# Splitting fourteen of sixteen blocks of the contraction instead of twelve, with fused choices and one buffer fewer for the second table

## The diff under test

Fourteen instead of twelve of the sixteen blocks of the contraction are split (`FULL_K`), in the queries and in the chunks of the first table. So each chunk has seven instead of six split halves, and two instead of four blocks go through the full fp32 matmul. The fourth place for gathered rows held the memory that the low parts of those blocks now need; it moves to `work[:, 0:D]`, which is in use by the queries and keys until these are stored, so the first 36 rows go through three places. That memory was the fifth of six places of the second table, which now has five. In the choices, pairs of operations of VectorE on the two halves (conversion, comparison, multiplication, sum) become one operation of twice the size each.

```diff
-FULL_K = 12
+FULL_K = 14
+THREE = 36
-def split_count(c, e):
-    return Q_HALVES + 6 * c + min(e, 6)
-V_PLACES = 6
+def split_u(c, e):
+    return Q_HALVES + 7 * c + min(e, 7)
+def split_v(c, e):
+    return Q_HALVES + 7 * CHUNKS + 6 * c + min(e, 6)
+V_PLACES = 5
...
 def place_of(r):
-    return r % 4
+    return r % 3 if r < THREE else (r - THREE - 1) % 4
...
-        gslot = [ring[:, 0, :], ring[:, 1, :], rows[:, 1, :], big[:, (KT + FULL_K) * SEQ:2 * KT * SEQ]]
-        late_slot = gslot
-        v_raw = wslot + [work[:, 0:D], big[:, 6 * D:7 * D]]
+        gslot = [ring[:, 0, :], ring[:, 1, :], rows[:, 1, :], work[:, 0:D]]
+        late_slot = [gslot[3], gslot[0], gslot[1], gslot[2]]
+        v_raw = wslot + [big[:, 6 * D:7 * D]]
...
 # ScalarE: the high parts
-                    act.wait_ge(halves_done, H_STREAM + n - (7 if slot in (2, 3) else 3))
+                    first_table = isinstance(n, int) and n < Q_HALVES + 8 * CHUNKS + 8
+                    act.wait_ge(halves_done, H_STREAM + n - (7 if slot == 3 or slot == 2 and not first_table else 3))
-                used = HALF // 2 if half and isinstance(n, int) and n < Q_HALVES else HALF
+                used = 6 * P if half and isinstance(n, int) and n < Q_HALVES else HALF
...
-                if x < Q_HALVES or x % 8 < 6:
+                if x < Q_HALVES or x % 8 < (7 if x < Q_HALVES + 8 * CHUNKS else 6):
                     high(x, x % 8, 16 * (U_PQ // NW + x // 8 + 1))
...
 # GpSimd: the gathered rows
-                if r >= NG:
-                    pool.wait_ge(row_used, r - NG + 1)
+                if r == THREE:
+                    for n in range(2):
+                        pool.wait_ge(key_stored[n], 16 * HEADS)
+                elif r >= 3:
+                    pool.wait_ge(row_used, r - 2 if r < THREE else r - 3)
...
 # VectorE: the choices
-                    dve.tensor_copy(i1f, i1)
-                    dve.tensor_copy(i2f, i2)
+                    dve.tensor_copy(topk[:, 80:112], topk[:, 32:64].bitcast(U32))
...
-                    dve.tensor_copy(c1f, c1)
-                    dve.tensor_copy(c2f, c2)
+                    dve.tensor_copy(c12f, topk[:, 128:160].bitcast(U32))
...
-                    dve.tensor_tensor(pick1, over_j(c1f), over_k(iota[:, :]), ALU.is_equal)
-                    dve.tensor_tensor(pick2, over_j(c2f), over_k(iota[:, :]), ALU.is_equal)
+                    both = pick.rearrange("p (k j) -> p k j", j=K)
+                    dve.tensor_tensor(both, c12f.rearrange("p (k a) -> p k a", a=1).broadcast_to([P, 2 * K, K]),
+                                      iota[:, :].rearrange("p (a j) -> p a j", a=1).broadcast_to([P, 2 * K, K]),
+                                      ALU.is_equal)
...
-                    dve.tensor_tensor(pick1, pick1, over_k(i1f), ALU.mult)
-                    dve.tensor_tensor(pick2, pick2, over_k(i2f), ALU.mult)
+                    each = pick.rearrange("p (s k j) -> p s k j", s=2, j=K)
+                    dve.tensor_tensor(each, each, topk[:, 80:112].rearrange("p (s a j) -> p s a j", s=2, a=1
+                                                                            ).broadcast_to([P, 2, K, K]), ALU.mult)
...
-                    dve.tensor_reduce(e1, pick1, AX.X, ALU.add)
-                    dve.tensor_reduce(e2, pick2, AX.X, ALU.add)
+                    dve.tensor_reduce(topk[:, 192:224], pick.rearrange("p (k j) -> p k j", j=K), AX.X, ALU.add)
...
 # TensorE: the chunks of the first table
-                        if q < 3:
-                            pe.wait_ge(halves_split, H_STREAM + split_count(c, 2 * q + half) + 1)
-                        elif half == 0:
-                            pe.wait_ge(w_landed[q], 16 * (U_PEER // NW + c + 1))
+                        if 2 * q + half < 7:
+                            pe.wait_ge(halves_split, H_STREAM + split_u(c, 2 * q + half) + 1)
...
-                                if q == 3:
+                                if kt >= FULL_K:
```

More of the change, by code:

```diff
@@ L205, in build @@
         src_full = big[:, FULL_K * SEQ:KT * SEQ].rearrange("p (k t) -> p k t", t=SEQ)
-        gslot = [ring[:, 0, :], ring[:, 1, :], rows[:, 1, :], big[:, (KT + FULL_K) * SEQ:2 * KT * SEQ]]
-        late_slot = gslot
-        v_raw = wslot + [work[:, 0:D], big[:, 6 * D:7 * D]]
+        gslot = [ring[:, 0, :], ring[:, 1, :], rows[:, 1, :], work[:, 0:D]]
+        late_slot = [gslot[3], gslot[0], gslot[1], gslot[2]]
+        v_raw = wslot + [big[:, 6 * D:7 * D]]
         v_low = [lo4[:, n, :, :] for n in range(NW)] + [
-            nc.alloc_sbuf_tensor_at("lo_work", [P, 2, HALF], F32R, offset=work_at)[:, :, :],
             nc.alloc_sbuf_tensor_at("lo_big", [P, 2, HALF], F32R, offset=big_at + 4 * 6 * D)[:, :, :]]
@@ L219, in choosing @@
         def choosing(flat):
-            return (flat[:, 512:768], flat[:, 768:1024], flat[:, 1024:1280],
-                    flat[:, 1280:1536].rearrange("p (k j) -> p k j", j=K),
-                    flat[:, 1536:1792].rearrange("p (k j) -> p k j", j=K))
+            return flat[:, 512:768], flat[:, 768:1024], flat[:, 1024:1280], flat[:, 1280:1792]
         spare = work[:, 2 * D:2 * D + 2 * BANK]
@@ L251, in build @@
         c1f, c2f, e1, e2 = (topk[:, 160 + 16 * n:176 + 16 * n] for n in range(4))
+        c12f = topk[:, 160:192]
         less, expo = topk[:, 224:240], topk[:, 240:256]
@@ L271, in build @@
         w_landed = [sem(f"w_landed{n}") for n in range(NW)]
-        v_landed = w_landed + [sem("v_landed4"), sem("v_landed5")]
+        v_landed = w_landed + [sem("v_landed4")]
         consts_landed = sem("consts_landed")
@@ L1012, in stream_low @@
                 if x < Q_HALVES:
-                    low(x, x % 8, HALF // 2 if x % 2 else HALF)
-                elif x % 8 < 6:
-                    low(split_count((x - Q_HALVES) // 8, x % 8), x % 8)
+                    low(x, x % 8, 6 * P if x % 2 else HALF)
+                elif x < Q_HALVES + 8 * CHUNKS and x % 8 < 7:
+                    low(split_u((x - Q_HALVES) // 8, x % 8), x % 8)
+                elif x >= Q_HALVES + 8 * CHUNKS and x % 8 < 6:
+                    low(split_v((x - Q_HALVES) // 8 - CHUNKS, x % 8), x % 8)
             for k in range(KT):
@@ L1044, in choose @@
                 cp = late_cp if late_stage else s_cp[par]
-                s_low, cand, cand_low, pick1, pick2 = choosing(late if late_stage else temps)
+                s_low, cand, cand_low, pick = choosing(late if late_stage else temps)
                 halves = ((v1, i1, cp[:, 0:NKEYS], s_low[:, 0:NKEYS]),
@@ L1271, in low_v @@
                 u, half = 4 * c + e // 2, e % 2
-                dve.wait_ge(hi_done, split_count(CHUNKS + c, e) + 1)
+                dve.wait_ge(hi_done, split_v(c, e) + 1)
                 dve.tensor_tensor(v_low[u % V_PLACES][:, half, :], v_raw[u % V_PLACES][:, half * HALF:(half + 1) * HALF],
@@ L1578, in chunk_outputs @@
                         if m < 3:
-                            pe.wait_ge(halves_split, H_STREAM + split_count(CHUNKS + c, 2 * m + half) + 1)
+                            pe.wait_ge(halves_split, H_STREAM + split_v(c, 2 * m + half) + 1)
                         elif half == 0:
```

## The computation

```python
# x: 512 tokens x 2048; a mixing block (retention + RG-LRU) comes first, unchanged here
def block(xb):                                     # 128 tokens at a time
    q = (xb @ w_pq).reshape(128, 8, 2, 128)        # queries
    s1 = einsum('thd,hnd->thn', q[:, :, 0], sub_keys[:, 0])
    s2 = einsum('thd,hnd->thn', q[:, :, 1], sub_keys[:, 1])
    v1, i1 = lax.top_k(s1, 16)
    v2, i2 = lax.top_k(s2, 16)
    cand = (v1[..., :, None] + v2[..., None, :]).reshape(128, 8, 256)
    vs, ci = lax.top_k(cand, 16)
    e1 = take_along_axis(i1, ci // 16, -1)
    e2 = take_along_axis(i2, ci % 16, -1)
    expert = e1 * 128 + e2                         # 16384 experts
    gates = softmax(vs)
    act = gelu(einsum('thkd,td->thk', peer_u[expert], xb))      # first table
    return einsum('thk,thkd->td', gates * act, peer_v[expert])  # second table
```

## The kernel as it stood

| what | value |
|---|---|
| median of three runs | 3012.17 us |
| the profiled execution's own time / its span | 3014.72 / 3012.9 us |
| PE busy | 2876.7 us (95%) |
| DVE busy | 2117.4 us (70%) |
| POOL busy | 1716.2 us (57%) |
| ACT busy | 717.4 us (24%) |
| mean DMA rate over the span | 286 GB/s |
| mean granted TensorE clock | 0.984 |

### Its profile

The page is one execution under the profiler, slowest core; times in us unless marked ns, Lnnn a source line. Parts: engine busy times, 40 slices in busy tenths (PEclk is TensorE's granted clock), DMA queues, the critical chain, the costliest instruction groups (busy, mean ns, idle before and its releaser), DMA issues.

```text
span 3012.9 us, 34909 instructions
## 1 busy us (share of the span) xinstructions
PE 2876.7 (95%) x12704; PEld 2308.5 (77%) x12704; DVE 2117.4 (70%) x3009; ACT 717.4 (24%) x1016; POOL 1716.2 (57%) x1029
## 2 busy tenths in 40 slices
PE   7999999999899999999999999999998999999996
PEld 6887777778767888888888888888865766676664
DVE  6006754530368788888888888888668987788778
ACT  1003320010122233222223222223232322232221
POOL 5666654546314376888888888888244333333331
PEclk9999999999999999999999999999999999999998
DMA  5222273242249999999999999999999999999995
GB/s 218 85 97 100 92 248 129 74 165 96 70 146 375 359 352 326 350 354 342 331 337 344 356 349 340 346 344 340 368 344 369 400 375 376 381 396 369 386 396 218
DMA packets 199733, 861.70 MB, mean 286 GB/s; under 512 B 56785, under 2 KB 86609, under 8 KB 106705
## 3 DMA queue, kind: packets, MB, share of 16 engines
q0 software_dynamic: 96256, 402.90, 36.5%
q1 hardware_dynamic: 64368, 400.58, 35.0%
q10 hardware_dynamic: 39008, 57.03, 5.2%
HBM read 809.97 MB, written 50.46 MB: 286 GB/s over the span
## 4 chain that ended last, share of the span: by engine, by line
PE 46%; POOL 18%; issue 13%; DVE 10%; DVEq 5%; DMA 4%; ACTq 2%; ACT 1%; POOLq 0%; SPq 0%
POOL gate_d L717 11%; PE psum L1592 4%; PE psum L1365 3%; PE psum L1367 3%; PE psum L1366 3%; POOL ring L697 3%; PE psum L1345 3%; PE psum L1346 3%; PE psum L1347 3%; PE psum L1594 3%; PE psum L1595 3%; PE psum L1596 3%; DMA work<-products,work 2%; DVE vg L1164 2%; PE psum L1550 2%
## 5 line engine op out<-in xcount | busy, mean ns | idle before, releaser
L717 POOL DMA_INDIRECT gate_d<-work x256 | 547.8, 2140 | 79.6 <-issue 77.7
L1557 PE MATMUL psum<-src_high,hi 128*128 128x384 f32 x1536 | 526.1, 343 | 17.0 <-DVE lo L1008 16.9
L1559 PE MATMUL psum<-src_high,lo 128*128 128x384 f32 x1536 | 514.5, 335 | 0.0
L1558 PE MATMUL psum<-src_low,hi 128*128 128x384 f32 x1536 | 514.4, 335 | 0.0
L545 ACT ACTIVATE hi<-ring 128x1024 fp32r<-128x1024 f32 x230 | 229.8, 1024 | 832.3 <-PE psum L1559 506.6
L697 POOL DMA_INDIRECT ring<-peer_v,work x128 | 177.1, 1383 | 316.3 <-DVE vg L1164 240.9
L1594 PE MATMUL psum<-hi,ab_high 128*128 128x512 f32 x768 | 319.4, 416 | 38.9 <-DVE lo L1273 29.2
L1550 PE MATMUL psum<-big,ring 128*128 128x384 f32 x1024 | 335.4, 486 | 0.0
L684 POOL TENSOR_TENSOR w_low<-ring,w_high 128x1024 fp32r<-128x1024 f32 x128 | 316.1, 2470 | 18.8 <-issue 0.2
L682 POOL TENSOR_SCALAR w_high<-ring 128x1024 fp32r<-128x1024 f32 x128 | 138.0, 1078 | 324.6 <-PE psum L1347 170.3
L1008 DVE TENSOR_TENSOR lo<-ring,hi 128x1024 fp32r<-128x1024 f32 x230 | 272.9, 1189 | 53.9 <-ACT hi L545 40.4
(11 more groups left out here) (265 smaller groups left out, 5316.5 us busy)
## 6 DMA issues: line engine op xcount, KB each, us to landing
ring<-u_units SPq DMA_DIRECT2D x128, 1024.0 KB, 7.0
ring<-peer_v SPq DMA_DIRECT2D x86, 1024.0 KB, 9.2
ring<-w_units SPq DMA_DIRECT2D x79, 1024.0 KB, 4.8
work<-peer_v SPq DMA_DIRECT2D x21, 1024.0 KB, 9.4
big<-peer_v SPq DMA_DIRECT2D x21, 1024.0 KB, 9.5
gate_d<-big ACTq DMA_DIRECT2D x16, 1024.0 KB, 14.2
products<-mid ACTq DMA_DIRECT2D x32, 512.0 KB
big<-gate_d SPq DMA_DIRECT2D x24, 512.0 KB, 9.3
```

The costliest lines, as they stand in the source:

```text
L717: pool.indirect_dma_start(gate_d, bass.IndirectOffsetOnAxis(st_s[side][:, j:j + 1], 0), val_s[side][:, j:j + 1], None, compute_op=ALU.add) ...
L1557: pe.matmul(dst, wh, src_high[:, kt, P:SEQ], start=(kt == 0), stop=False)
L1558: pe.matmul(dst, wh, src_low[:, kt, P:SEQ], start=False, stop=False)
L1559: mm = pe.matmul(dst, wl, src_high[:, kt, P:SEQ], start=False, stop=False)
```

## Expected

The prediction took TensorE to set the pace in the chunks, bounding the gain at 41 us; with 17 us for new waits on low parts and 3 for the second table, 3012 - 41 + 17 + 3 = 2991 us, within 2967 to 3020.

## Measured

The kernel needs nearly the same time, 0.29% more.

| | before | after |
|---|---|---|
| median of twelve runs | 3013.61 us (3005.54 to 3017.69) | 3022.86 us (3008.58 to 3030.25) |
| ratio, 95% interval | | 1.0029 (1.0015 to 1.0042) |
| the profiled execution's own time / its span | 3014.72 / 3012.9 us | 3030.25 / 3028.4 us |
| PE, DVE, POOL, ACT busy | 95, 70, 57, 24% | 94, 71, 57, 25% |

The change makes the kernel slower by 0.3%. The profiled execution after is the longest of its twelve, so the two traces differ by 15.5 us where the medians differ by 9.3 us.

A forecast was written before the change was run, and what follows sets the result against it.

The forecast's parts named there:

- TensorE sets the pace: Chunks of the first table: TensorE paces them, a chunk takes 35.28 us, with PE busy for 200.00 of 200 us or little less.
- The tile prices: Chunks: 0.655 us per full fp32 tile, 0.517 us per split one; 8 tiles changed give 1.10 us a chunk, 35 us over 32.
- The queries: Queries: 32 such tiles with 512 instead of 384 columns, scaled by columns, an estimate, gain 6 us.
- The term for new waits of TensorE on low parts: Chunks: VectorE at about 90% busy, already waiting for gathered rows, makes PE wait anew on low parts, 15 to 20 us.
- The fused choices: VectorE in the chunks: fused operations and halved small conversions give back about 20 us, an estimate, over some 26 choices.
- One place fewer: Second table: PE isn't filled (193.02 of 200 us) with DMA at 0.97; one place fewer costs 0 to 5 us.
- The way to the other side: Both stages: DMA limits, chunks gain nothing, late rows and shallower prefetch stall: about 3025 us; slower by over 0.2% had 0.13.

## Afterwards

### Why the prediction was wrong

The prediction was 2991 us, within 2967 to 3020; the median is 3022.86 us, 0.3% slower than before, where it gave a slower kernel 13%.

**The main cause: GpSimd's queue of gathers and scatters sets the pace of the chunks, and the change made that queue longer instead of shorter.** GpSimd fetches the rows of the first token tile, VectorE waits for them in its fixed order, its low parts come late, and TensorE waits for those. With every second of the 256 scatters left out and all else as changed, every chunk took its floor, the shortest distance of two chunks, of 34.3 us, and the kernel 2954.3 us; the kernel before with the same omission took 35.3 us a chunk and 2985.7 us. The change so gains 31 us where GpSimd has room. The next table has GpSimd's busy time and the 0.3 us gap ahead of each of its instructions, per chunk, over the 27 chunks in which it has scatters and gathers to do:

| kernel | GpSimd's queue | a chunk | floor |
|---|---|---|---|
| before | 35.6 us | 36.2 us | 35.3 us |
| after | 36.4 us | 36.9 us | 34.3 us |
| after, with twelve blocks split | 35.3 us | 36.0 us | 35.3 us |
| after, seventh low part cut to 16 columns | 35.7 us | 36.1 us | 34.3 us |
| after, gathered rows of half the size | 35.8 us | 36.1 us | 34.3 us |
| after, maxima with one input for the low parts | 35.4 us | 36.1 us | 34.3 us |
| after, half the scatters | 22.9 us | 34.3 us | 34.3 us |
| before, half the scatters | 22.2 us | 35.3 us | 35.3 us |

Where the queue is as long as the floor or longer, a chunk is 0.3 to 0.7 us longer than the queue; where it is shorter, the chunk is at the floor. Before the change the queue and TensorE's floor were nearly equal, so a lower floor alone had almost nothing to gain.

**"TensorE sets the pace" was the step that failed.** It was read from PE at 200.00 of 200 us between 1200 and 1400 us of the kernel before, with DVE (VectorE) at 173 us. The same row had POOL (GpSimd) at 172.87 us in 90 instructions; with 0.305 us ahead of each, that is 200 of 200 us too. A full PE told nothing of how close the next engine was, and GpSimd had no term in the sum.

**The tile prices held.** 0.655 us for an unsplit tile and 0.517 us for a split one gave 1.10 us a chunk; the floor fell from 35.28 to 34.28 us, 1.00 us, so 31 us over the 31 distances, against 35 predicted for 32 chunks. The queries gave 2 to 3 us, not 6: the first chunk begins at about 1030.2 us instead of 1032.9 us, where the unsplit part's start less the split tiles ahead of it is taken as the beginning (an estimate), and 2.1 us earlier between the two kernels with half the scatters.

**The term for new waits of TensorE on low parts, 15 to 20 us, was the mis-sized one.** The 31 chunk distances lay 74.5 us above the floor after and 25.5 us before, so the term measured 49 us in the profiled executions, of which that of the kernel after is the longest of its twelve. Of these, 32.5 us are the waits themselves (49.4 less 16.9 us), and about 8 us, an estimate, are TensorE's clock, granted at half for 24 us of the chunks instead of 7. The reason given, a fuller VectorE that already waits for rows, names the place where it shows, and VectorE's part is real: with the seventh low part of a chunk cut to 16 columns the kernel took 3012.0 us. But 34 us less VectorE work bought 11 us; its waits for rows grew from 119 to 130 us.

**Why slower, and not just no gain.** The scatters themselves got longer, 2.232 us on average for 2.140, 23.5 us over 256, and that is nearly all of the growth of GpSimd's busy time in the chunks, 929.0 us for 905.0. A scatter that begins while none of VectorE's long instructions runs takes 1.59 us; one that begins in the middle of a subtraction or multiply-add on two SBUF tensors takes up to 3.7 us, about what is left of that instruction and 1.4 us more. The Trainium skill, SBUF — State Buffer, "Who interferes with whom", says that a VectorE instruction with two SBUF inputs contends with a GpSimd instruction that reads SBUF, and that one with at most one SBUF input, outside the 2-port perf modes, doesn't. The trace agrees: with a maximum of the same 1.23 us on one input in place of the low parts, the scatters that began in it took 1.57 us, where those that began in a low part took 2.09 us, and the kernel took 3010.1 us. The change adds 32 such subtractions and packs the rest closer, so 65% of the scatters begin in a long two-input instruction, for 57% before. At the mean durations of the kernel before, an estimate, these shares alone give 19 of the 23.5 us. That the whole slowdown comes from this overlap isn't shown: the kernel with maxima was 13 us faster than the kernel after, but the one with half the bytes in each gathered row was 17 us faster too.

**The fused choices were priced rightly, and were worth nothing.** A pair of 0.42 us operations became one of 0.69 us, 0.15 us saved of each of three pairs, and four conversions of 0.17 to 0.20 us became two of 0.18 and 0.21 us; that is some 18 us over 23 choices, for about 20 us predicted. But with twelve blocks split and all the rest as changed, the kernel took 3012.4 us, ratio 0.9995 (0.9979 to 1.0010) to the kernel before, with a GpSimd queue of 35.3 us a chunk for 35.6: what VectorE is spared there hardly shortens that queue.

**The second table.** One place fewer for the blocks of the second table was put at a cost of 0 to 5 us. The 31 distances of its chunks take 775.7 us for 772.9, and 771.9 us in the kernel with twelve split blocks and five places, so no cost shows beyond the 3 us by which such kernels differ.

**The way to the other side was named with the wrong engine.** The case for a slower kernel, "DMA is the true limit", gave 3025 us, near what was measured, and late rows that hold up the low parts were part of it. But with rows of half the size the DMA engines fell from 0.97 to 0.79 busy, and the chunks still took 1112.5 us, 50 us above the floor; and with half the scatters left out every chunk was at its floor with the DMA engines at 0.97. So the near number is luck as far as the engine goes, and a DMA share near 1 isn't a limit by itself here.

### What to carry to other kernels

Before one engine is made faster, add to every other engine's busy time its short gaps, over the stretch in which it has work, and divide by the number of periods. An engine that comes out over the new, shorter period (GpSimd with 35.6 us for 34.3 here) takes the gain, even if it is nowhere named as a wait of the engine that looks full. Two engines can be full at once: TensorE and GpSimd both filled the same 200 us. Follow a wait back more than one step: TensorE on a low part, VectorE on a row, the row on GpSimd's place in its queue. Time saved on VectorE ahead of such a wait is in part waited off again, and two-input work added to VectorE can lengthen the gathers and scatters that GpSimd issues beside it.

### What the runs showed of the hardware

- A scatter of 128 values on GpSimd takes about 1.6 us, or 2.8 to 3.0 us on average when it begins while VectorE multiplies and adds two SBUF tensors of 128x2048 (2.3 us). In the kernel after, the scatter's duration and what was left of VectorE's two-input instruction at its start (0 where none ran) correlate with 0.93. Only what runs at the scatter's start is seen to count: of the 89 scatters that began outside, 74 had VectorE begin such an instruction before they ended, and these took 1.59 us on average too.
- A gather of 128 rows keeps GpSimd for 1.00 us, for 1.50 us on average when it begins in a two-input subtraction of 1.23 us, and for 2.17 us when it begins in a multiply-add (kernel after, 27 chunks). About 0.3 us lie ahead of each scatter and gather.
- VectorE's own instructions don't get longer beside them: the multiply-adds on a row take 2.27 to 2.42 us in both kernels.
- In or right after waits of TensorE in the chunks the granted clock fell to 0.50, and the starts of its small matmuls lay 0.32 us apart instead of 0.17.
- The DMA engines showed 0.97 busy at 342 GB/s in the chunks, and 0.97 at 362 GB/s when half the scatters were left out.
